# The odd layer's gates by seven products instead of eight, between keys and queries

### What is the reference?

```python
def odd_mixer(h, w_in, sink, w_out, slopes):
    proj = h @ w_in                                       # h: 1024 x 1024, w_in: 1024 x 2560
    qc, kc, vc, gc = jnp.split(proj, [C_Q, C_Q + C_KV, C_Q + 2 * C_KV], axis=-1)   # 1024, 256, 256, 1024 wide
    oc = windowed_sink_attention(qc.reshape(...), kc.reshape(...), vc.reshape(...), sink, slopes)
    return (oc * jax.nn.silu(gc)) @ w_out
```

### What was edited?

The gates run between keys and queries, and by Winograd's form of Strassen's algorithm: 2x2 blocks, seven products for eight. A unit is one 256-row by 256-column block of the weights: SyncE loads its four 128x128 blocks, GpSimd makes four sums of them, ScalarE and VectorE split seven blocks of 128 columns, and TensorE runs 7 products of 3 matmuls, 21 in all; there are 16 units, four for each of four pairs of output tiles. Two buffers hold units. Four sums of the input are needed for each of the four pairs of its tiles; they are made once, and need the input in full precision, which is re-added from its high and low parts, tiles 0 to 3 on VectorE, 4 to 7 on GpSimd after the last low part. VectorE makes the sums and the low parts of the sums, ScalarE the high parts. The seven products are combined into two tiles of gates by VectorE and ScalarE (`dve_gates`, `act_gates`). The bias load now waits for the last query. Cut to its core:

```diff
-        self.slabs("qo", run(wo, 0, 8))
-        self.slabs("go", run(wo, 1536, 8), pairs=(0, 1))
+        self.slabs("qo", run(wo, 0, 8), pairs=(0, 1))
+        self.held |= {self.no["qo", 0], self.no["qo", 1]}
...
         self.sp_spill(e, "spill3", lambda j: [(self.s.dve, ("h5", j))])
+        self.sp_weights(e, self.no["ko", 1] + 1)
+        for u in range(GATE_UNITS):
+            e.wait_ge(*self.s.w_lo.to(("v", u - 2) if u > 1 else self.no["ko", u]))
+            e.dma_start(self.gate_raw(u)[:, 0:512], self.dr["go_units"][u]).then_inc(*self.s.v[u % 2].up(u))
+        for n in range(2):
+            e.wait_ge(*self.s.w_lo.to(("v", GATE_UNITS - 2 + n)))
+            self.sp_weights(e, self.no["qo", n] + 1)
         self.sp_weights(e, self.no["oo", 0] + 2)
-        e.wait_ge(*self.s.mm.to(("go", 7)))
+        e.wait_ge(*self.s.mm.to(("qo", 7)))
...
         self.pe_linear(e, "ko", self.XH, self.XL, ready, lambda j: [(s.act, ("ko", j))])
+        self.pe_gates(e)
         self.pe_linear(e, "qo", self.XH, self.XL, ready, lambda j: [(s.act, ("qo", j))])
-        self.pe_linear(e, "go", self.XH, self.XL, ready, lambda j: [(s.act, ("go", j))])
...
+    def gate_raw(self, u):
+        return self.sb["wf"][(self.no["ko", 0] + u) % 2]
+    def gate_unit(self, u):
+        i = (self.no["ko", 0] + u) % 2
+        return self.sb["VH"][i], self.sb["VL"][i]
+    def gate_unit_done(self, u):
+        return ("go", u // 4, 6) if u % 4 == 3 else ("go unit", u)
...
+    def gate_x(self, k, a):
+        if a in (0, 1, 5):
+            j, ts = 2 * k + (a > 0), slice(512 * (a == 5), 512 * (a == 5) + 512)
+            return self.XH[:, j, ts], self.XL[:, j, ts]
+        i = {4: 0, 2: 1, 3: 2, 6: 3}[a]
+        return self.sb["FTH"][k][:, i, :], self.sb["FTL"][k][:, i, :]
+    def pool_odd(self, e):
+        s = self.s
+        e.wait_ge(*s.lo.to(("x5", 7)))
+        for j in range(4, 8):
+            e.tensor_tensor(self.sb["FTX"][j // 2][:, j % 2, :], self.XH[:, j, :].bitcast(F32),
+                            self.XL[:, j, :].bitcast(F32), ALU.add).then_inc(*s.pool.up(("x5", j)))
+        for u in range(GATE_UNITS):
+            self.pool_gate_unit(e, u)
+    def dve_gate_x(self, e, k):
+        for j in (2 * k, 2 * k + 1):
+            e.wait_ge(*self.s.lo.to(("x5", j)))
+            e.tensor_tensor(self.sb["FTX"][k][:, j % 2, :], self.XH[:, j, :].bitcast(F32),
+                            self.XL[:, j, :].bitcast(F32), ALU.add).then_inc(*self.s.dve.up(("go x", j)))
+    def pool_gate_unit(self, e, u):
+        R, count = self.gate_raw(u), self.s.pool
+        a21, a11, a12, a22, s1, s2, s3, s4 = (R[:, 128 * i:128 * i + 128] for i in range(8))
+        e.wait_ge(*self.s.v[u % 2].to(u))
+        e.tensor_tensor(s1, a21, a22, ALU.add).then_inc(*count.up(("go s1", u)))
+        e.tensor_tensor(s3, a11, a21, ALU.subtract).then_inc(*count.up())
+        e.wait_ge(*count.to(("go s1", u)))
+        e.tensor_tensor(s2, s1, a11, ALU.subtract).then_inc(*count.up(("go s2", u)))
+        e.wait_ge(*count.to(("go s2", u)))
+        e.tensor_tensor(s4, a12, s2, ALU.subtract).then_inc(*count.up(("go s", u)))
+    def act_gate_unit(self, e, u):
+        if u < GATE_UNITS:
+            e.wait_ge(*self.s.pool.to(("go s", u)))
+            e.wait_ge(*self.s.mm.to(self.gate_unit_done(u - 2) if u > 1 else ("ko", u)))
+            e.activation(self.gate_unit(u)[0][:, :], self.gate_raw(u)[:, 128:1024],
+                         ACT.Copy).then_inc(*self.s.w_hi.up(("v", u)))
+    def dve_gate_unit(self, e, u):
+        if u < GATE_UNITS:
+            hi, lo = self.gate_unit(u)
+            e.wait_ge(*self.s.w_hi.to(("v", u)))
+            e.tensor_tensor(lo[:, :], self.gate_raw(u)[:, 128:1024], hi[:, :].bitcast(F32),
+                            ALU.subtract).then_inc(*self.s.w_lo.up(("v", u)))
+    def dve_gate_sums(self, e, k):
+        x, f, count = self.sb["FTX"][k], self.sb["FTF"][k], self.s.dve
+        b11, b12, b21, b22 = x[:, 0, 0:512], x[:, 0, 512:1024], x[:, 1, 0:512], x[:, 1, 512:1024]
+        e.wait_ge(*(self.s.dve.to(("go x", 2 * k + 1)) if k < 2 else self.s.pool.to(("x5", 2 * k + 1))))
+        e.tensor_tensor(f[:, 0, :], b12, b11, ALU.subtract).then_inc(*count.up(("go t1", k)))
+        e.tensor_tensor(f[:, 2, :], b22, b12, ALU.subtract).then_inc(*count.up())
+        e.wait_ge(*count.to(("go t1", k)))
+        e.tensor_tensor(f[:, 1, :], b22, f[:, 0, :], ALU.subtract).then_inc(*count.up(("go t2", k)))
+        e.wait_ge(*count.to(("go t2", k)))
+        e.tensor_tensor(f[:, 3, :], f[:, 1, :], b21, ALU.subtract).then_inc(*count.up(("go t", k)))
+    def act_gate_form(self, e, k):
+        e.wait_ge(*self.s.dve.to(("go t", k)))
+        e.activation(self.sb["FTH"][k][:, :, :], self.sb["FTF"][k][:, :, :],
+                     ACT.Copy).then_inc(*self.s.hi.up(("go form", k)))
+    def dve_gate_form(self, e, k):
+        e.wait_ge(*self.s.hi.to(("go form", k)))
+        e.tensor_tensor(self.sb["FTL"][k][:, :, :], self.sb["FTF"][k][:, :, :], self.sb["FTH"][k][:, :, :].bitcast(F32),
+                        ALU.subtract).then_inc(*self.s.lo.up(("go form", k)))
+    def pe_gates(self, e):
+        s = self.s
+        for u in range(GATE_UNITS):
+            m, k = u // 4, u % 4
+            wh, wl = self.gate_unit(u)
+            e.wait_ge(*s.w_hi.to(("v", u)))
+            e.wait_ge(*s.w_lo.to(("v", u)))
+            if m == 0:
+                e.wait_ge(*s.lo.to(("go form", k)))
+            for a in range(7):
+                out, slot = self.gate_bank(m, a)
+                if k == 0:
+                    i = 7 * m + a
+                    if i < 8:
+                        self.pe_place(e, slot)
+                    else:
+                        count, key = self.gate_drained(i - 8)
+                        e.wait_ge(*count.to(key))
+                c = slice(128 * WEIGHT_OF[a], 128 * WEIGHT_OF[a] + 128)
+                ins = self.three(e, out, wh[:, c], wl[:, c], *self.gate_x(k, a), k == 0, k == 3)
+                if k == 3:
+                    ins.then_inc(*s.mm.up(("go", m, a)))
+                elif a == 6:
+                    ins.then_inc(*s.mm.up(("go unit", u)))
...
+    def act_gates(self, e):
+        s, T = self.s, self.T
+        def gates(m):
+            for i in range(2):
+                e.wait_ge(*s.dve.to(("go c21" if i else "go c12", m)))
+                e.activation(T[i], T[i], ACT.Silu).then_inc(*s.act.up(("go", 2 * m + i)))
+                e.wait_ge(*s.act.here())
+                e.dma_start(self.dr["gT"][:, 2 * m + i, :], T[i]).then_inc(*s.g[2 * m + i].up("odd"))
+        for u in range(GATE_UNITS):
+            m, k = u // 4, u % 4
+            if u:
+                self.act_gate_unit(e, u + 1)
+            if k == 0 and m:
+                gates(m - 1)
+            if u == GATE_UNITS - 1:
+                e.wait_ge(*s.mm.to(self.gate_unit_done(u - 1)))
+                self.act_weights(e, self.no["qo", 0])
+            if k == 3:
...
+                e.activation(T[0][:, 0:512], self.gate_bank(m, 0)[0], ACT.Copy).then_inc(*s.act.up(("go p1", m)))
+        e.wait_ge(*s.mm.to(self.gate_unit_done(GATE_UNITS - 1)))
+        self.act_weights(e, self.no["qo", 1])
+        gates(3)
+    def dve_gates(self, e):
+        s, T = self.s, self.T
+        g0, g1, v0, v1 = T[0][:, 0:512], T[0][:, 512:1024], T[1][:, 0:512], T[1][:, 512:1024]
+        def first(m):
+            p = lambda a: self.gate_bank(m, a)[0]
+            e.wait_ge(*s.mm.to(("go", m, 2)))
+            e.wait_ge(*s.act.to(("go p1", m)))
+            e.tensor_tensor(g1, g0, p(2), ALU.add).then_inc(*s.dve.up(("go u2", m)))
+            e.tensor_tensor(g0, g0, p(1), ALU.add).then_inc(*s.dve.up(("go c11", m)))
+            e.wait_ge(*s.mm.to(("go", m, 3)))
+            e.wait_ge(*s.dve.to(("go u2", m)))
+            e.tensor_tensor(v0, g1, p(3), ALU.add).then_inc(*s.dve.up(("go u3", m)))
+            e.wait_ge(*s.mm.to(("go", m, 4)))
+            e.tensor_tensor(g1, g1, p(4), ALU.add).then_inc(*s.dve.up(("go u4", m)))
+            e.wait_ge(*s.dve.to(("go u3", m)))
+            e.tensor_tensor(v1, v0, p(4), ALU.add).then_inc(*s.dve.up(("go c22", m)))
+        def second(m):
+            p = lambda a: self.gate_bank(m, a)[0]
+            e.wait_ge(*s.mm.to(("go", m, 5)))
+            e.wait_ge(*s.dve.to(("go u4", m)))
+            e.tensor_tensor(g1, g1, p(5), ALU.add).then_inc(*s.dve.up(("go c12", m)))
+            e.wait_ge(*s.mm.to(("go", m, 6)))
+            e.wait_ge(*s.dve.to(("go c22", m)))
+            e.tensor_tensor(v0, v0, p(6), ALU.subtract).then_inc(*s.dve.up(("go c21", m)))
+        for u in range(GATE_UNITS):
+            m, k = u // 4, u % 4
+            if u:
+                self.dve_gate_unit(e, u + 1)
+            if k == 0 and m:
+                second(m - 1)
+            if u == GATE_UNITS - 1:
+                self.dve_weights(e, self.no["qo", 0])
+            if k == 3:
+                first(m)
+        second(3)
```

(86 more changed lines are left out.)

### Where does the old version spend its time?

One profiled execution on the slowest core, in us unless ns is written; L12 is line 12 of the kernel. 1 busy time (PEld: TensorE's weight loads), 2 busy tenths in 40 slices (PEclk: granted clock), 3 DMA queues, 4 the chain that ended last, 5 costly groups with the idle time before them and its releaser, 6 DMA issues.

```text
span 2911.1 us, 37370 instructions
## 1 busy us (share of the span) xinstructions
PE 2809.6 (97%) x14198; PEld 2344.0 (81%) x14198; DVE 1868.6 (64%) x2554; ACT 1298.0 (45%) x2086; POOL 720.9 (25%) x921
## 2 busy tenths in 40 slices
PE   8999999999999999999999999899999899999998
PEld 7877787778888778888888778788888778888986
DVE  7564475764456788887334745789878745318974
ACT  5321347432454322223112345678767624417851
POOL 0000003300002666663000011466545200004520
PEclk9999999999999999999999999999999999999999
DMA  4111333232311344446311323100001331131032
GB/s 150 54 44 56 124 107 135 93 116 87 102 59 55 106 151 156 144 148 227 105 47 42 111 73 91 40 1 16 8 15 37 109 109 40 48 94 65 18 117 73
DMA packets 201521, 245.46 MB, mean 84 GB/s; under 512 B 11776, under 2 KB 152320, under 8 KB 199808
## 3 DMA queue, kind: packets, MB, share of 16 engines
q1 hardware_dynamic: 184320, 186.37, 20.0%
q0 software_dynamic: 9104, 28.32, 3.2%
q10 hardware_dynamic: 7920, 28.38, 2.9%
HBM read 192.11 MB, written 46.20 MB: 82 GB/s over the span
## 4 chain that ended last, share of the span: by engine, by line
PE 83%; DVE 8%; issue 2%; ACT 2%; POOL 2%; DMA 1%; ACTq 0%; DVEq 0%; SPq 0%; POOLq 0%
PE P L349 47%; PE P L286 5%; PE P L289 5%; PE P L291 5%; PE P L290 5%; PE P L2728 4%; PE P L318 2%; PE P L2742 2%; PE P L2741 1%; PE P L1116 1%; PE P L1590 1%; PE P L3334 1%; DVE U L1839 1%; POOL T L2990 1%; PE P L3328 1%
## 5 line engine op out<-in xcount | busy, mean ns | idle before, releaser
L273 DVE TENSOR_TENSOR wl<-wf,wh 128x1024 fp32r<-128x1024 f32 (+3 forms) x163 | 192.8, 1183 | 658.9 <-ACT wh L265 658.4
L265 ACT ACTIVATE wh<-wf 128x1024 fp32r<-128x1024 f32 (+3 forms) x163 | 167.0, 1025 | 766.7 <-PE P L349 705.5
L349 PE MATMUL P<-XH,wh 128*128 128x512 f32 (+1 forms) x1232 | 385.1, 394 | 6.2 <-DVE TMP L1393 2.5
L349 PE MATMUL P<-XL,wh 128*128 128x512 f32 (+1 forms) x1232 | 381.3, 391 | 0.0
L349 PE MATMUL P<-XH,wl 128*128 128x512 f32 (+1 forms) x1232 | 381.0, 391 | 0.0
L2990 POOL TENSOR_TENSOR T<-T,WST 128x512 f32<-128x512 f32 x256 | 260.9, 1040 | 219.8 <-DVE WST L2960 197.0
L349 PEld LDWEIGHTS P<-XH,wh 128*128 128x128 f32 (+1 forms) x1232 | 229.4, 187 | 61.4 <-issue 12.0
L349 PEld LDWEIGHTS P<-XH,wl 128*128 128x128 f32 (+1 forms) x1232 | 229.8, 187 | 51.1
L349 PEld LDWEIGHTS P<-XL,wh 128*128 128x128 f32 (+1 forms) x1232 | 229.8, 187 | 51.0
L289 PE MATMUL P<-FO,U 128*128 128x512 f32 x616 | 242.6, 394 | 8.3 <-DVE T L2103 6.6
L290 PE MATMUL P<-FO,U 128*128 128x512 f32 x616 | 240.1, 390 | 0.0
(11 more groups left out here) (478 smaller groups left out, 6257.1 us busy)
## 6 DMA issues: line engine op xcount, KB each, us to landing
AW<-ada_t POOLq DMA_DIRECT2D x96, 256.0 KB, 3.5
wf<-gu_units SPq DMA_DIRECT2D x88, 256.0 KB, 3.0
H<-scratch_h SPq DMA_DIRECT2D x32, 512.0 KB, 6.3
wf<-w_in SPq DMA_DIRECT2D x28, 512.0 KB, 3.8
scratch_h<-H SPq DMA_DIRECT2D x24, 512.0 KB, 5.7
scratch_g<-T ACTq DMA_DIRECT2D x22, 512.0 KB, 3.0
scratch_f<-T ACTq DMA_DIRECT2D x22, 512.0 KB, 3.2
wf<-odd_w_in SPq DMA_DIRECT2D x20, 512.0 KB, 4.0
```

Source lines behind the costliest of these rows:

```text
L265: e.activation(self.sb["wh"][i % 2][:, 0:m], self.sb["wf"][i % 2][:, 0:m], ACT.Copy).then_inc(*self.s.w_hi.up(i))
L273: e.tensor_tensor(l, f, h.bitcast(F32), ALU.subtract).then_inc(*self.s.w_lo.up(i))
L349: ins = e.matmul(self.P[slot][0:m, t:t1], w, x[:, k, t:t1], start=first and k == 0, stop=last and k == kb - 1)
```

### How long did it take before?

| what | us or share |
|---|---|
| median of 3 runs (2911.27 to 2911.9) | 2911.7 |
| the profiled execution, its own time | 2912.97 |
| its span in the profile | 2911.1 |
| TensorE busy | 2809.6, 97% |
| VectorE busy | 1868.6, 64% |
| ScalarE busy | 1298.0, 45% |
| GpSimd busy | 720.9, 25% |
| chain that ended last: TensorE, of it line 349 | 83%, 47% |
| granted TensorE clock, mean | 0.986 |

### What was expected?

The prediction took TensorE to be the bound where the change acts; -10.9 us for fewer matmuls, +8 for waiting ahead of the gates and +2.9 at the end summed to nothing: 2911.5 us, range 2906 to 2917.

### Did it help?

Run time stayed within half a per cent, up by 0.24%.

The changed kernel took 2919.88 us (median of 6, 2915.11 to 2923.37), the kernel before 2911.48 beside it (median of 6, 2907.81 to 2914.12). The ratio is 1.0024, with a 95% interval of 1.0015 to 1.0034: 7.0 us slower, 4.4 to 9.9. The prediction was no change, 2906 to 2917; the time lies above that range.

What follows compares the result with a forecast made beforehand.

Steps and rivals of the forecast that it cites:

- 48 matmuls fewer: In the gates, on TensorE: matmuls fall from 384 to 336, which takes off 10.9 us.
- GpSimd's adding costs 3 us: Beside VectorE's work ahead of the gates: GpSimd's adds slow VectorE's operations, put at 3 us.
- VectorE's own chain of 34.3 us: After the values, until the third unit's weights: VectorE's queued work ends at 2462.2, so TensorE waits about 5 us.
- Later units keep up: In later gate units: some 2.5 us of preparation for each 4.75 us of TensorE, so they should keep up.
- Queries last cost 2.9 us at the end: Behind the last query: VectorE finishes it after ScalarE's copies, then splits the bias, about 8.3 us, 2.9 more.
- The strongest way to slower: GpSimd's adds stretch VectorE's chain by 60% over half of it: wait some 15 us, 2919 us; slower by over 0.2%: 0.18.

### Why was the prediction wrong?

The prediction took 10.9 us off TensorE for 48 matmuls fewer, put 5 us back for work of VectorE ahead of the gates' third unit (a unit is one block of weights with its 21 matmuls), 3 us for GpSimd adding beside VectorE, and 2.9 us at the end, and so forecast no change, at 2911.5 us. The kernel got 7.0 us slower by the ratio (2919.88 against 2911.48 us by the medians).

**The main cause: between the values and the gates VectorE has more work than TensorE gives it time for, and GpSimd's four re-adds of the input (high and low part added again), which run at the same time, make five of VectorE's operations take 14.1 us instead of 5.5.** TensorE waits for the keys' weights and for the first two units, and the time of the 48 matmuls saved is spent there and more. With the products alone, and none of the re-adds, sums and splits of the input, the stage from the values' last matmul to the values' turning took 186.7 us; with all of them 201.7. That is 15.0 us lost where 8 were forecast. With GpSimd's four adds alone left out it took 194.8, and the kernel 2913.04 us, equal to before within its interval (ratio 0.9993 to 1.0010). So 6.9 of the 15.0 us are GpSimd's four adds, and 8.1 the rest. With the four adds done by VectorE instead, the stage took 198.5 us and the kernel 2917.03. Each stage is one execution, and the clock alone moved it by 1.4 us between two that are otherwise the same (last section), so these shares are good to a microsecond or two.

Point by point:

- *48 matmuls fewer are 10.9 us less: right.* The products alone made the stage 10.8 us shorter than before.
- *GpSimd's adding costs 3 us: this step failed.* It measured 6.9. It was priced as a part of the stretch of one low part, from 1.09 to 1.75 us. But here both engines had a full queue for 13 us. Five operations of VectorE that take 5.5 us without the adds took 14.1 with them, 8.6 more. That is near GpSimd's own time, by an estimate: GpSimd's 128x1024 multiplies elsewhere in the trace before take 1.90 to 2.43 us each (the means of their lines), so 7.6 to 9.7 for four. It also fell on a step that the forecast held safe, the low part of the keys' weights: TensorE's wait before the keys went from 1.16 to 4.60 us.
- *VectorE's own chain of 34.3 us, from the keys' weights to the third unit's, costs TensorE 5 us: the chain was about right, its price too low.* It measured 8.1. Without GpSimd's four adds the third unit was ready 36.0 us behind the weights of the keys; of these, 1.9 us are VectorE's operations stretched while GpSimd makes its sums of weights, which no run leaves out. The 8.1 us are waits of 1.50 and 3.33 us, 2.6 us of matmuls at the lower clock behind the longer one (13 at 0.43 us instead of 0.23, granted clock 0.50, that is 1.2 GHz), and 0.7 us at the edges of the two waits. The 1.50 us wait was not in the sum: the first unit's third product goes to a bank of PSUM that ScalarE has to empty first by copying the second key, and that copy stands in ScalarE's queue behind the split of the input's last sums.
- *Lower clock: not in the sum.* In the changed kernel it cost 1.7 us behind the wait of 4.60 (8 matmuls) and 2.5 behind that of 3.36 (12 matmuls).
- *Later units keep up: right.* From the middle of the second unit to the last gate TensorE was busy for 68.9 of 68.9 us.
- *Queries last cost 2.9 us at the end: the size right, the reason only in part.* The scores began 2.8 us later than before, by the path that the forecast named: ScalarE's copies of the last query, VectorE's low part, the split of the bias. But with the split moved ahead of the last query's low parts the scores began 5.4 us behind the query again, and the kernel still took 2920.27 us: the first maximum on VectorE came 10.1 us behind the last query instead of 10.4, because it waits for all that VectorE has queued, in either order.
- *The strongest way to slower* was that GpSimd's adds stretch the chain to a wait of 15 us and the time to 2919. The sum came out so, 15.0 us, but partly by luck: it was put together as 5 us of VectorE's own and 10 of GpSimd's, and the runs showed 8.1 and 6.9.

Is the other half really VectorE's queue? When the low parts of the keys and the memsets beside them were moved behind the third unit, TensorE's wait before the second unit went from 3.36 us to none, and one of 5.37 us came up before the fourth unit, where they then stood; the kernel took 2923.04 us. With the same order and without GpSimd's adds the wait there was 5.21 us and the kernel took 2914.58. The wait follows VectorE's work. What was not tried is to spread that work over many units; each leaves VectorE 4.75 us, of which a unit's low part takes 1.1.

The sum, from the two profiles: 10.8 us less, 15.0 more in the stage, 2.8 more behind it is 7.0; 1.2 us lie ahead of the stage, in unchanged code, and 0.2 behind the first scores, which gives the 8.4 us between the two spans (2911.1 and 2919.5).

### What carries over to other kernels?

Fewer products on the engine that bounds the program pay only if their preparation fits into the time that other engines have free ahead of them; add that preparation up along the one engine's queue, from its first free moment to the moment the products start. Where VectorE and GpSimd both work on SBUF operands with full queues, as here, add their times rather than stretch one by a share, and look at who waits for VectorE in that time: here four adds lengthened the stage by 6.9 us on GpSimd and by 3.7 on VectorE itself. Work moved in one piece behind a deadline took its wait with it here, and an order changed within one engine's queue gained nothing where something waited for the end of that queue.

### What did the runs show of the hardware?

VectorE and GpSimd held each other up for 13 us. From 2422.8 to 2436.8 us VectorE did five operations on SBUF operands that take 5.5 us without GpSimd's adds, and GpSimd four adds in 13.25 us. 14.1 us less 5.5 leaves 8.6 us by which VectorE was held up, which lies within the estimate of 7.6 to 9.7 us for GpSimd's four adds by themselves; no run has them without VectorE beside them. The Trainium skill says of this, in "SBUF — State Buffer", section "Who interferes with whom", that a VectorE instruction with two SBUF inputs contends with a GpSimd instruction that reads SBUF, by an exclusive lock and not by sharing. The trace agrees: 5.5 us and 7.6 to 9.7 us make 13.1 to 15.2, and the stretch took 14.0.

TensorE's clock does not follow the length of a wait alone. Busy time by stretch in the changed kernel, behind the wait of 4.60 us ahead of the keys and for the second unit behind a wait of 3.36 us (clock is the third column from the end):

```profile
2430.70:2434.30 3.60, 3.53 (x9) 2.79 (x10) 3.60 (x2) 0.00 (x0) 3.60 (x2) 0.53 0.25 77
2466.30:2471.60 5.30, 5.23 (x12) 4.13 (x13) 4.70 (x5) 0.00 (x0) 1.60 (x4) 0.50 0.20 53
```

and for the second unit in the kernel with the bias split moved ahead of the last query's low parts, which is the same up to there, behind a wait of 3.36 us as well:

```profile
2464.60:2469.60 5.00, 4.95 (x21) 3.86 (x21) 4.40 (x5) 0.00 (x0) 1.29 (x3) 1.00 0.17 56
```

Of the two second units, one ran 12 matmuls at 1.2 GHz (granted clock 0.50), the other 21 at 2.4 GHz (1.00) in less time. The second lost 0.9 us of that again, waiting for the third unit's weights; its stage took 200.3 us against 201.7. What decides between the two is not shown.
